# Second norm's adaLN blocks loaded and multiplied at other places, gate weights in two loads, eight even shares of the products

**Profiler page.** How to read it: one execution, slowest core, us unless ns; L and a number is a source line. 1 busy time by engine, 2 the same in 40 slices (tenths; PEclk the granted TensorE clock), 3 DMA queues, 4 the chain that set the end, 5 groups by cost and what they waited for, 6 DMA issues and landing times.

```text
span 890.8 us, 17628 instructions; the slowest of 8 cores (881.0 to 890.8 us)
## 1 busy us (share of the span) xinstructions
PE 843.5 (95%) x7376; PEld 706.3 (79%) x7376; DVE 542.9 (61%) x1004; ACT 312.1 (35%) x529; POOL 184.8 (21%) x314
## 2 busy tenths in 40 slices
PE   4899999899989989999999999999999999899998
PEld 3577877566867877888888888888888899889998
DVE  1789758688278766777777738777753132244420
ACT  4366334467535235433331124443433201120000
POOL 3800078888000221111110001111112400000000
PEclk9999999999989979999999999999999999999999
DMA  8943322567434752555575544555544495989940
GB/s 264 337 149 109 106 89 65 128 138 162 98 137 154 248 170 79 191 204 206 210 259 204 209 151 171 193 176 181 199 147 128 159 299 160 303 276 323 316 143 21
DMA packets 44671, 161.78 MB, mean 182 GB/s; under 512 B 6160, under 2 KB 10672, under 8 KB 38192
## 3 DMA queue, kind: packets, MB, share of 16 engines
q1 hardware_dynamic: 44400, 160.05, 55.7%
q10 hardware_dynamic: 192, 0.61, 0.4%
HBM read 158.11 MB, written 0.43 MB: 178 GB/s over the span
## 4 chain that ended last, share of the span: by engine, by line
PE 82%; DVE 7%; DMA 5%; ACT 3%; issue 3%; SPq 1%; DVEq 0%; ACTq 0%
PE pj L1397 49%; PE pj L1384 8%; PE pa L1384 4%; PE pb L1384 4%; DMA ada_w<-in_ada_w 2%; PE pj L1415 2%; DVE ada_acc L963 2%; PE pj L1803 1%; DVE w_lo L952 1%; PE pn L1620 1%; DMA xT<-in_x 1%; PE pb L1422 1%; PE pj L1632 1%; PE pn L1567 1%; PE pj L1485 1%
## 5 line engine op out<-in xcount | busy, mean ns | idle before, releaser
L662 ACT ACTIVATE w_hi<-w_raw 128x1024 fp32r<-128x1024 f32 (+2 forms) x88 | 96.5, 1098 | 261.6 <-PE pj L1397 255.2
L1397 PE MATMUL pj<-h_hi,w_hi 128*128 128x512 f32 x448 | 177.6, 396 | 1.2 <-ACT gpad L889 1.2
L1397 PE MATMUL pj<-h_hi,w_lo 128*128 128x512 f32 x448 | 174.6, 390 | 0.0
L1397 PE MATMUL pj<-h_lo,w_hi 128*128 128x512 f32 x448 | 174.5, 389 | 0.0
L952 DVE TENSOR_TENSOR w_lo<-w_raw,w_hi 128x1024 fp32r<-128x1024 f32 (+2 forms) x88 | 112.6, 1280 | 83.9 <-ACT w_hi L662 83.6
L963 DVE SCALAR_TENSOR_TENSOR ada_acc<-ada_w,cond,ada_acc 128x256 f32<-128x256 f32 x216 | 111.1, 580 | 0.0
L1397 PEld LDWEIGHTS pj<-h_hi,w_hi 128*128 128x128 f32 x448 | 84.1, 188 | 22.4 <-issue 4.1
L1397 PEld LDWEIGHTS pj<-h_hi,w_lo 128*128 128x128 f32 x448 | 84.1, 188 | 18.2
L1397 PEld LDWEIGHTS pj<-h_lo,w_hi 128*128 128x128 f32 x448 | 84.2, 188 | 16.7
L636 POOL TENSOR_TENSOR hid_lo<-hidf,hid_hi 128x512 fp32r<-128x512 f32 x22 | 29.0, 1319 | 284.2 <-ACT hid_hi L894 284.2
L1397 PE MATMUL pj<-hid_hi,w_hi 128*128 128x512 f32 x176 | 70.2, 399 | 0.0
(11 more groups left out here) (334 smaller groups left out, 1445.3 us busy)
## 6 DMA issues: line engine op xcount, KB each, us to landing
ada_w<-in_ada_w SPq DMA_DIRECT2D x40, 1024.0 KB, 6.8
w_raw<-in_ffn_w_gate SPq DMA_DIRECT2D x24, 512.0 KB, 4.4
w_raw<-in_ffn_w_up SPq DMA_DIRECT2D x24, 512.0 KB, 4.8
w_raw<-in_ffn_w_down SPq DMA_DIRECT2D x16, 704.0 KB, 5.3
ring<-in_ffn_w_gate SPq DMA_DIRECT2D x17, 512.0 KB, 7.4
ring<-in_ffn_w_up SPq DMA_DIRECT2D x17, 512.0 KB, 7.9
ada<-in_ada_w SPq DMA_DIRECT2D x8, 1024.0 KB, 25.4
w_raw<-in_ab_w_in SPq DMA_DIRECT2D x16, 512.0 KB, 3.9
```

What stands on the lines that cost most here:

```text
L662: nc.scalar.activation(w_hi[u][:, 0:k, :], w_raw[u][:, 0:k, :], ACT.Copy).then_inc(w_hi_ready, 1)
L1397: ins = mm(acc[u], w[u][:, j, :], x(j), start=(i == 0 and p == 0), stop=(i == k - 1 and p == 2))
```

**Starting point.**

| | us |
|---|---|
| median of 3 runs | 892.23 |
| lowest, highest | 890.8, 892.62 |
| profiled execution, its own time | 892.64 |
| its span on the slowest core (core 7) | 890.8 |
| spans of the 8 cores | 881.0 to 890.8 |
| TensorE busy in that span | 843.5 (95%) |
| VectorE busy | 542.9 (61%) |
| granted TensorE clock, mean of core 7 | 0.985 |

**Computes.**

```python
mod = cond @ ada_w[layer] + ada_b[layer]
sh_m, sc_m, g_m, sh_f, sc_f, g_f = jnp.split(mod, 6, axis=-1)
h = _modulate(_rms_norm(x, norm_mix_g[layer]), sh_m, sc_m)
u, q, k, v = split(h @ w_in)
y_a = s5(u)                                        # state space, then gelu
y_a = y_a * jax.nn.sigmoid(y_a @ w_glu + b_glu)    # "the gate": 512 x 512
y_b = dilated_attention(q, k, v)
x = x + g_m * (concat(y_a, y_b) @ w_out)           # 1024 x 1024
h = _modulate(_rms_norm(x, norm_ffn_g[layer]), sh_f, sc_f)   # "the second norm"
x = x + g_f * _channel_mixer(h)
```

**Modification.**

- `ada_w2` moves from 0 and 8 KB to 105.25 and 113.25 KB of the work area. The first two block loads are issued between bias loads 21 and 22, and (once `cp` is complete) between 27 and 28, where before they were issued after half of the attention output.
- VectorE multiplies block 0 before the last head pair's `result_full`, and block 1 behind `result_low`, ahead of the first `ya` copy. Before, both stood among the `ya` copies. The six others are spread as 54 instructions over the eight jobs (6 or 7 before each), not nine before each of six jobs.
- The gate's four jobs take weights from two loads of two jobs each (`turn(n)` counts buffers). The sigmoid table is loaded ahead.
- The `cp` scratch moves out of `w_raw`, and the second norm's scratch moves. The first pair of jobs after the norm runs five of its eight tiles in pairs, not six.

```diff
+def turn(n):
+    return n if n < J_GLU + 2 else n - 2
...
-        ctmp = [w[:, 4:, :].rearrange(...) for w in w_raw]
+        ctmp = [at(f"ctmp{i}", 113.25 + 2.25 * i, [P, 4, STEPS + 1, CH]) for i in range(2)]
-        ada_w2 = [at(f"ada_w2{i}", 8 * i, [P, KD, ADA]) for i in range(2)]
+        ada_w2 = [at(f"ada_w2{i}", 105.25 + 8 * i, [P, KD, ADA]) for i in range(2)]
...
+        MIX_SUMS = {1: 2, 2: 3, 4: 4, 5: 5, 6: 6}
...
             def load(n):
-                wait_pos(sp_e, w_lo_ready, n - 1)
+                wait_pos(sp_e, w_lo_ready, turn(n) - 1)
...
             for n in range(BIAS_FIRST, TILES):
                 wait_pos(sp_e, a_m, n - BIAS + 1 if n - BIAS >= BIAS_FIRST else 0)
                 bias_load(n)
                 if n in LAY_OUT:
                     lay_out(*LAY_OUT[n])
+                if n == 21:
+                    mix_load(0)
+                if n == 27:
+                    sp_e.wait_ge(cp_done, 8)
+                    mix_load(1)
...
-            sp_e.wait_ge(a_o, TILES // 2)
-            mix_load(0)
-            mix_load(1)
-            for n in range(J_GLU + 2, JOBS):
+            mix_load(2)
+            mix_load(3)
+            for n in range(J_OUT, JOBS):
                 load(n)
-                if n == J_GLU + 3:
-                    mix_load(2)
-                    mix_load(3)
...
             def next_split(n):
                 a.wait_ge(job_done, n + 1)
-                if n + 2 < JOBS:
+                if n == J_GLU + 1:
+                    split(J_OUT)
+                elif n + 2 < JOBS and n not in (J_GLU, J_GLU + 2):
                     split(n + 2)
...
             split(J_GLU)
             split(J_GLU + 1)
+            preload(ACT.Sigmoid)
             ya_high(2)
             ya_high(3)
...
+            def mix_part(i):
+                m, k = 2 + i // PRODUCTS, i % PRODUCTS
+                w, sums = ada_w2[m % 2], ada_acc2[m % 2]
+                if k == 0:
+                    v.wait_ge(ada_m_in[m % 2], 16 * (m // 2 + 1))
+                    v.wait_ge(ada_red, HALF0 + ADA_IN + m - 1)
+                product(m, w, sums, ada_v, k)
...
             def x_stage(first, gate):
                 for j in range(KD):
-                    if first == J_OUT and j < KD - 2:
-                        mix_step(2 + j)
+                    if first == J_OUT:
+                        total = PRODUCTS * (ADA_MIX - 2)
+                        for i in range(total * j // KD, total * (j + 1) // KD):
+                            mix_part(i)
...
+            mix_step(0)
             result_full(HEADS // 2 - 1)
             result_low(HEADS // 2 - 1)
             v.wait_ge(yb_lo, HEADS // 2)
+            mix_step(1)
             for q in range(4):
-                if q < 2:
-                    mix_step(q)
-                if q == 2:
-                    low(J_GLU)
-                    low(J_GLU + 1)
                 ...                      # ya copy, ya_lo
+                if q >= 2:
+                    low(J_GLU + q - 2)
             for k in range(4):
-                low(J_GLU + k + 2)
                 ...                      # sig, mixa_lo
+                if u:
+                    low(J_OUT + k // 2)
...
             mix_sum(0)
+            mix_sum(1)
             by_channel(3)
             for k in range(4):
-                job(J_GLU + k, ...)
+                gate_job(k)
...
-                        two_jobs(n, KD, range(6))
+                        two_jobs(n, KD, range(5))
```

More of the change, by code:

```diff
@@ L74 @@
 LOW_G = (1, 4, 6)
+def turn(n):
+    return n if n < J_GLU + 2 else n - 2
 def depth(n):
-    if J_GLU <= n < J_OUT:
-        return 4
     if any(first <= n < first + KD for first in J_DOWN):
@@ L183, in build @@
         cp = [[[at(f"cp{q}{d}{r}", cp_at[q][2 * d + r], [P, 4, STEPS + 1, CH]) for r in range(2)] for d in range(2)] for q in range(4)]
-        ctmp = [w[:, 4:, :].rearrange("p k c -> p (k c)")[:, 0:4 * (STEPS + 1) * CH].rearrange("p (k j c) -> p k j c", k=4, c=CH) for w in w_raw]
+        ctmp = [at(f"ctmp{i}", 113.25 + 2.25 * i, [P, 4, STEPS + 1, CH]) for i in range(2)]
         yn = [at(f"yn{b}", 52 + 2 * b, [P, STEPS, 4, CH]) for b in range(2)]
@@ L196, in build @@
         mixa_lo = at("mixa_lo", 96, [P, 4, TOK], F32R)
[L199 to L202, removed]
+        nt1 = [at(f"nt1{i}", (128, 130, 132)[i], [P, TOK]) for i in range(3)]
+        hf1 = [at(f"hf1{i}", kb, [P, TOK]) for i, kb in enumerate((134, 68))]
+        sq_later = [[at(f"sq_later{k}{i}", kb + 2 * i, [P, TOK]) for i in range(2)] for k, kb in enumerate((122, 113))]
+        sq_acc = [at(f"sq_acc{k}", kb, [P, TOK]) for k, kb in enumerate((126, 117))]
         hid_hi = at("hid_hi", 32, [P, FH, TOK], F32R)
@@ L305, in weights_of @@
             if n < J_OUT:
-                return t["s5_w_glu"][n - J_GLU]
+                return t["s5_w_glu"][2 * (n - J_GLU):2 * (n - J_GLU) + 2].rearrange("j p k c -> p j k c")
             if n < J_UP[0]:
@@ L377, in load @@
             def load(n):
-                wait_pos(sp_e, w_lo_ready, n - 1)
-                sp_e.dma_start(w_raw[n % 2][:, 0:depth(n), :], weights_of(n)).then_inc(raw_in[n % 2], 16)
+                wait_pos(sp_e, w_lo_ready, turn(n) - 1)
+                dst = w_raw[n % 2][:, 0:depth(n), :]
+                if J_GLU <= n < J_OUT:
+                    dst = dst.rearrange("p (j k) c -> p j k c", j=2)
+                sp_e.dma_start(dst, weights_of(n)).then_inc(raw_in[n % 2], 16)
             def ada_load(e):
@@ L477, in _ @@
                 ring_load(c)
-            sp_e.wait_ge(w_lo_ready, JOBS)
+            sp_e.wait_ge(w_lo_ready, turn(JOBS))
             for c in range(RING_EARLY, RING_EARLY + 2):
@@ L526, in accumulate @@
                     if j == 0:
-                        nc.gpsimd.tensor_copy(sq_acc[:, :], sq_later[0][:, :]).then_inc(n_add, 1)
+                        nc.gpsimd.tensor_copy(sq_acc[k - 1][:, :], sq_later[k - 1][0][:, :]).then_inc(n_add, 1)
                     else:
                         g.wait_ge(n_add, (KD - 1) * (k - 1) + j)
-                        nc.gpsimd.tensor_tensor(sq_acc[:, :], sq_acc[:, :], sq_later[j % 2][:, :], ALU.add).then_inc(n_add, 1)
+                        nc.gpsimd.tensor_tensor(sq_acc[k - 1][:, :], sq_acc[k - 1][:, :], sq_later[k - 1][j % 2][:, :], ALU.add).then_inc(n_add, 1)
             g.wait_ge(s5_in, 16)
@@ L660, in split @@
                 u, k = n % 2, depth(n)
-                a.wait_ge(raw_in[u], 16 * (n // 2 + 1))
+                a.wait_ge(raw_in[u], 16 * (turn(n) // 2 + 1))
                 nc.scalar.activation(w_hi[u][:, 0:k, :], w_raw[u][:, 0:k, :], ACT.Copy).then_inc(w_hi_ready, 1)
@@ L872, in x_stage @@
                         a.wait_ge(evac[j % 2], (first + j) // 2 + 1)
-                        square(k, j, sq_later[j % 2])
+                        square(k, j, sq_later[k - 1][j % 2])
             x_stage(J_OUT, 1)
@@ L950, in low, with product @@
                 u, k = n % 2, depth(n)
-                v.wait_ge(w_hi_ready, n + 1)
+                v.wait_ge(w_hi_ready, turn(n) + 1)
                 nc.vector.tensor_tensor(w_lo[u][:, 0:k, :], w_raw[u][:, 0:k, :], w_hi[u][:, 0:k, :].bitcast(F32),
                                         ALU.subtract).then_inc(w_lo_ready, 1)
-            def products(e, w, sums, done):
[L957 to L966, removed]
+            def product(e, w, sums, done, k):
+                out = sums[k % 2][:, :]
+                if k == KD:
+                    v.wait_ge(done, PRODUCTS * e + KD)
+                    ins = nc.vector.tensor_tensor(sums[0][:, :], sums[0][:, :], sums[1][:, :], ALU.add)
+                elif k < 2:
+                    ins = nc.vector.tensor_scalar(out, w[:, k, :], cond[:, k:k + 1], None, ALU.mult)
+                else:
+                    v.wait_ge(done, PRODUCTS * e + k - 1)
+                    ins = nc.vector.scalar_tensor_tensor(out, w[:, k, :], cond[:, k:k + 1], out, ALU.mult, ALU.add)
+                ins.then_inc(done, 1)
+            def products(e, w, sums, done):
+                for k in range(PRODUCTS):
+                    product(e, w, sums, done, k)
             def mix_step(m):
@@ L1390, in job @@
                 wait_pos(pe, evac[u], n // 2)
-                pe.wait_ge(w_lo_ready, n + 1)
+                pe.wait_ge(w_lo_ready, turn(n) + 1)
                 for i in range(k):
@@ L1403, in two_jobs @@
                     wait_pos(pe, evac[(n + u) % 2], (n + u) // 2)
-                    pe.wait_ge(w_lo_ready, n + u + 1)
+                    pe.wait_ge(w_lo_ready, turn(n + u) + 1)
                 for j in tiles_in:
@@ L1440, in ada_columns, with gate_job @@
                 ins.then_inc(ada_red, 1)
+            def gate_job(k):
+                u, w = k % 2, k // 2
+                wait_pos(pe, evac[u], (J_GLU + k) // 2)
+                pe.wait_ge(w_lo_ready, J_GLU + w + 1)
+                for j in range(4):
+                    if k == 0:
+                        pe.wait_ge(ya_l, j + 1)
```

(24 more changed lines are left out.)

**Effect.** The kernel needs nearly the same time, 0.44% more.

| | before | after |
|---|---|---|
| median of 12 runs, us | 892.71 | 896.03 |
| ratio after to before | | 1.0044 (95%: 1.0029 to 1.006) |
| span of the profiled execution, core 7 | 890.8 | 894.0 |
| spans of the 8 cores | 881.0 to 890.8 | 889.1 to 894.0 |
| VectorE busy, core 7 | 542.9 | 547.3 |

The medians also hold disturbed executions, which the ratio leaves out. The change costs 0.44%, some 3.9 us. 896.03 us lies outside the range that was given, above it.

The account below looks back on a forecast made before the run. Bounds: a 7.1 us adaLN block wait before the gate, then low-clock TensorE; in the projection TensorE, busy 44.0 of 45 us. Gains 4.2 (1.8, 2.0, 0.4) minus a 3.3 stall: 0.9 us faster, 891.3 us, range 887.5 to 895.5.

Parts of the forecast that it names:

- The blocked queue stalls the end of attention: End of attention: bias tiles 28 to 31, queued behind block 1's gated load, arrive late; costs 2.4 to 4.2 us, say 3.3.
- Even at best the wait alone costs 2.4 us: Score tile 28: bias issued about 220.8, landing 4.4 us later at best, 225.2 against use at 222.8; low end 2.4 us.
- The stall drops TensorE to its lower clock, 2.5 to 3 us more: Last attention tiles and output matmuls: strongest way to slower, outside the sum, about 894.5 us; slower by over 0.2%: 0.27.
- The projection starts 1.8 us earlier: Attention's end to projection: later gate jobs lose the table load and one round of weights; about 1.8 us off.
- The projection gives 2.0 us: Output projection: products fall from 3.5 to 2.6 us per job, below TensorE's 5.7, making it TensorE-bound; about 2.0 us off.
- Five paired tiles give 0.4 us: After the norm: five paired tiles instead of six take 0.4 us off.

**Why the prediction was wrong.**

**Main cause.** The kernel is 3.9 us slower (ratio 1.0044) because the second 1 MB adaLN block is put into the load queue behind a wait and directly ahead of the last four attention bias tiles. They are issued at least 7 us later than before (the last by 225.1 us instead of 217.8) and then land in 7.0 us. Score tile 28 comes 4.3 us late, TensorE stands idle for 2.7 to 5.2 us (mean 4.1), its granted clock falls to the 1.2 GHz level, and the rest of attention takes 2.1 us more. That is +6.4 us against 2.9 us which all else in the change gives back. With the wait and the block's load both put behind the bias tiles, and nothing else altered, the stretch from score tile 27 to the end of attention went from 24.2 back to 17.9 us (17.8 before), and the kernel to 0.9983 of the one before.

Point by point:

- **"The blocked queue stalls the end of attention": right as a place, wrong in size.** It was put at 2.4 to 4.2 us, and 3.3 was taken. The traces of eight cores show 6.4 us: 4.3 us until tile 28 and 2.1 us behind it. This is the first of the two steps that failed, and the larger one. It took the bias tiles' landing from the median of a stretch with mixed traffic (4.4 us) and let the megabyte add at most 1.8 us, though the trace of the kernel before showed loads of 1 MB landing in 7.1 and 7.9 us, and these tiles stood behind one. They landed in 7.0 us on the profiled core.
- **"Even at best the wait alone costs 2.4 us": wrong.** With only the wait added to the kernel before, attention's end came 0.2 us later. The tiles then landed in 3.7 us, tile 28 was 0.4 us late on average, and the following tiles made up for half of that. With the wait kept and the megabyte behind everything small, score tile 27 to the end of attention took 17.9 us. The first of the two block loads, also a megabyte in front of bias tiles but without a wait, cost nothing (13.0 us from score tile 20 to 27, as before). So the wait alone is nearly free, and so is an early megabyte whose followers have time. The two together are not.
- **"The stall drops TensorE to its lower clock, 2.5 to 3 us more": named as the way to slower, and it happened.** The clock was 0.66 and 0.77 in two stretches of 6 us with 5.0 us of idle TensorE in the first, and from tile 28 on attention took 2.05 us more. On the profiled core 2.0 us of that are three groups of matmuls at the lower clock (5.1 us instead of 3.1); everything behind them took as long as before. It was kept out of the sum, although in the kernel before a shorter idle time, 3.3 us ahead of the gate, was followed by a clock of 0.55. Its own price, 2.5 to 3 us on top of 891.3, gives 893.8 to 894.3 us and not 894.5. The Trainium skill, "TensorE: Matmul & The Clock Gate", Part 1, knows two levels, 1.2 and 2.4 GHz; the trace agrees, with sixteen matmuls of one form at 1.97 and at 1.09 us.
- **"The projection starts 1.8 us earlier" relative to the end of attention: right, a little small.** Its two parts are +1.3 us (ScalarE rounds two double weight tiles and loads the sigmoid table ahead of the last `ya` tiles) and -3.8 us (no table load and less rounding inside the gate). Net -2.4 us. These causes are read from ScalarE's order in the trace; no run changed them alone.
- **"The projection gives 2.0 us": wrong, 0.0.** This is the second step that failed. It took 5.7 us as TensorE's time for one job. That holds a job's 24 matmuls alone and leaves out the matmuls between the jobs that sum the adaLN products. TensorE had stood idle for only 1.0 us of the 48 us before on the profiled core (0.3 us on the least delayed ones), so 2.0 us were not there to win. Its own part became 0.8 us shorter (46.9 instead of 47.7 us), in part because one group of these sums now follows the last job. The 0.8 us was lost again at the end, where the last `xT` came 0.9 us behind the last matmul instead of 0.04. The last products stand ahead of it, behind weights that landed late: with these weights loaded before block 7 the lag was 0.35 us and the projection 47.3 us. VectorE's slower products (single ones up to 1.52 us instead of 0.47, 42.2 us busy instead of 37.5) did not delay TensorE inside the stage.
- **Not in the prediction: 0.5 us more from the last `xT` to the norm's first result.** It stayed (0.6 us) with the weights loaded in time. One group of sums (0.5 us of matmuls) now stands there; that it is the cause was not tried.
- **"Five paired tiles give 0.4 us": right in direction,** 0.9 us measured. No run changed this part alone.

With the measured terms the sum is 6.4 - 2.4 + 0.0 + 0.5 - 0.9 = 3.5 us (rounded), and the ratio says 3.9. The forecast was 0.9 us faster. Of the 4.4 us between it and this sum, 3.1 come from the stall's size (6.4 instead of 3.3) and 2.0 from the projection, and the other terms give back 0.6. Either miss alone would have left the time inside the range.

**What to carry to other kernels.**

A prefetch into an in-order load queue has two prices: what it waits for, and what it carries in front of the loads behind it. Here the wait alone cost 0.2 us, a megabyte whose followers had time cost nothing, and both together cost 6.4 us. So a large load gated by a late event belongs behind the small loads that are needed next, and in front of nothing urgent. For the landing time of a small load look at what stands ahead of it in the queue at that moment, not at the median of a stretch. Before counting on a gain in a stage that one engine fills, look how long that engine is idle there: it was 1.0 us, and 2.0 us had been counted. And if the stall leaves TensorE idle for some microseconds, add the work that follows it at the lower clock.

**What the runs showed of the hardware.**

- **VectorE's products slow beside GpSimd's adds.** A product of 128x256 took 0.47 us alone and up to 1.52 us when GpSimd's 128x512 add ran at the same time (309.2 to 311.0 us), while the add took 1.8 instead of 1.53 us. The Trainium skill, "SBUF — State Buffer", section "Who interferes with whom", says that a VectorE instruction with two SBUF inputs contends with a GpSimd instruction that reads SBUF; these products read the weights and their own sum, and the trace agrees. It did not keep TensorE waiting inside the projection, whose matmuls ended after 46.9 us on every core.
- **Landing by what stands ahead.** The same four 256 KB loads, at the same point of the program, landed in 3.7 and 4.0 us with nothing in front and in 7.0 us behind 1 MB (medians of the four, one core each). The first of the four landed after 2.5 to 3.4 us on all cores where no 1 MB load was near. With one issued 2 us behind it, it took 5.0 us on some cores and 2.6 to 2.8 us on others. So a large load close behind may slow them too; the cause was not separated.
- **Idle and clock.** Before, 3.3 us of idle TensorE ahead of the gate were followed by a mean clock of 0.51 over the next 6 us; in the changed kernel 3.5 us of idle at the same place by 0.76 over the next 6 us. Similar gaps do not cost the same.
